# A fused three-block forward pass: pool gates and pool projections by turns, low parts on GpSimd, inverse sums stored as rows, memory's probabilities first

## The edit

Pool gates come ahead and then by turns with pool projections, in the order of the weight stream too; the index scores of query blocks 2 and 3 are split in halves between them, and the choosing is cut into other portions. Gate and projection are multiplied straight from PSUM, so the copy of the projection goes. From the second unit after the mixed one to the first after the last projection, GpSimd makes the low part of the weights. In the windows the inverse sums are turned on TensorE, copied to a row tile by VectorE, and stored from there. In memory attention the probabilities of heads 0 to 2 stand earlier in VectorE's and ScalarE's order, ahead of some feeds.

```diff
@@ -199,11 +200,21 @@
     return t.unsqueeze(2).to_broadcast([P, n, w])
 
 
+def low_by_gpsimd(m, u):
+
+    return m.unit.get(("mixed", 3), 0) + 2 <= u <= m.unit.get(("a", KD - 1), 0) + 1
+
+
+def split(m, s, u):
+
+    return s["unit_low" if low_by_gpsimd(m, u) else "unit_split"](u)
+
+
 def sync_program(e, m, s, n_units):
 
     for u in range(n_units):
         if u >= RING:
-            e.wait_ge(*s["unit_split"](u - RING))
+            e.wait_ge(*split(m, s, u - RING))
         e.dma_start(m.RAW[:, u % RING, :], m.ins["ws"][u]).then_inc(*s[f"raw{u % RING}"].add(u))
         if u < RING:
             for k in ((1,), (2, 3), (4, 5), (6, 7))[u]:
...
@@ -217,12 +228,16 @@
     e.wait_ge(*s["stored"](KD - 1))
 
 
-def gpsimd_program(e, m, s):
+def gpsimd_program(e, m, s, n_units):
 
     e.memset(m.UP[:, 0, 0:T], 0.0).then_inc(*s["zeros"].add())
     e.memset(m.ONES[:, :], 1.0).then_inc(*s["ones"].add())
     e.wait_ge(*s["rowed"]())
     e.dma_start(m.ins["scratch"], m.ROW[0:8, :].unsqueeze(1).to_broadcast([8, P, 384])).then_inc(*s["stored_rows"].add())
+    for u in range(m.unit.get(("mixed", 3), 0) + 2, m.unit.get(("a", KD - 1), 0) + 1 + 1):
+        e.wait_ge(*s["unit_hi"](u))
+        e.tensor_tensor(m.WL[:, u % RING, :], m.RAW[:, u % RING, :], m.WH[:, u % RING, :].bitcast(F32), ALU.subtract).then_inc(
+            *s["unit_low"].add(u))
     e.wait_ge(*s["stored_rows"]())
     e.dma_start(m.STRIP[:, :, :], m.ins["scratch"].rearrange("h p c -> h (p c)")[:, 127:127 + P * 383]
                 .rearrange("h (p c) -> p h c", c=383)[:, :, 0:256]).then_inc(*s["strip"].add())
...
@@ -239,9 +254,9 @@
 
         def weights(c, t):
 
-            e.wait_ge(*s["step"]("winweight", L, c, t))
-            e.dma_start(m.ins["weights"][L, c, t].rearrange("h q p -> p (h q)"), m.ST[:, 48 + 8 * t:56 + 8 * t],
-                        allow_slow_non_contiguous=True).then_inc(*s["weights"].add(L, c, t))
+            e.wait_ge(*s["moved"]("winweight", L, c, t))
+            e.dma_start(m.ins["weights"][L, c, t].rearrange("h q p -> (h q) p"), m.WROW[t][:, :]).then_inc(
+                *s["weights"].add(L, c, t))
             e.wait_ge(*s["weights"](L, c, t))
             if c:
                 e.wait_ge(*s["evened"]("win", L, c - 1, t))
...
@@ -438,16 +453,30 @@
             mm(psum[4][0:8, 0:384], m.PAR[0:32, Q_TAB:Q_TAB + 8], m.CON[0:32, C_HOT:C_HOT + 384], True, True).then_inc(
                 *s["rows"].add())
             emptied[4] = s["rowed"]()
+
+    def poolgate(j):
+        dense(A_hi, A_lo, KD, ("poolgate", j), "gated")
+
+    def pool_part(j):
+        dense(lambda k: m.BH[:, 4 + k, :], lambda k: m.BL[:, 4 + k, :], 4, ("a", j), "merged", more=j % 2 == 0,
+              need=lambda k: e.wait_ge(*s["lo"]("mixed", k)))
+
+    poolgate(0)
+    index_scores(2, (0, 1))
     for g in range(4):
         e.wait_ge(*s["lo"]("pooled", g))
         dense(lambda k: m.BH[:, g, :], lambda k: m.BL[:, g, :], 1, ("mixed", g), "lo", more=g < 3)
-    index_scores(2)
-    index_scores(3)
-    for j in range(KD):
-        dense(lambda k: m.BH[:, 4 + k, :], lambda k: m.BL[:, 4 + k, :], 4, ("a", j), "copied", more=j % 2 == 0,
-              need=lambda k: e.wait_ge(*s["lo"]("mixed", k)))
-    for j in range(KD):
-        dense(A_hi, A_lo, KD, ("poolgate", j), "gated")
+    index_scores(2, (2, 3))
+    poolgate(1)
+    index_scores(3, (0, 1))
+    pool_part(0)
+    pool_part(1)
+    index_scores(3, (2, 3))
+    for j in range(2, KD, 2):
+        poolgate(j)
+        poolgate(j + 1)
+        pool_part(j)
+        pool_part(j + 1)
 
 
     def query(h):
...
@@ -697,6 +726,14 @@
                         w.then_inc(*s["turned"].add("win", L, c, t, hh, b))
                         emptied[b] = s["copied"]("pwt", L, c, t, hh, b)
 
+        def win_weights(c, t):
+
+            b = m.bank["winweight", L, c, t] = next_bank()
+            e.wait_ge(*s["step"]("winweight", L, c, t))
+            free(b)
+            turn(psum[b][0:8, 0:P], m.ST[:, 48 + 8 * t:56 + 8 * t]).then_inc(*s["turned"].add("winweight", L, c, t))
+            emptied[b] = s["moved"]("winweight", L, c, t)
+
         def win_values(c, t):
             e.wait_ge(*s["copied"]("pwt", L, c, t, 0, 3))
             e.wait_ge(*s["copied"]("pwt", L, c, t, 1, 5))
...
@@ -759,6 +796,7 @@
             emptied[7] = s["chunked"]("y", L, c, g)
 
         def pair_end(c):
+            win_weights(c, 1)
             win_values(c, 1)
             chunk_out(c, 1)
...
@@ -784,6 +822,8 @@
             chunk_out(c, 0)
             zb = next_bank()
             gate_half(c, 1, 0, zb)
+            win_weights(c, 0)
+            place["tile"] += 1
             chunk_state(c, 0)
             gate_half(c, 1, 1, zb)
             win_turn(c, 1)
...
@@ -930,19 +970,27 @@
         if g == 0:
             e.wait_ge(*s["rows"]())
             copy(m.ROW[0:8, :], m.psum[4][0:8, 0:384], "rowed")
+
+    def pool_gate(j):
+        feed(m.unit["poolgate", j] + 3)
+        e.wait_ge(*s["gated"]("poolgate", j))
+        tanh(m.G[:, j, :], m.SQ[:, j % 2, :], "poolgate", j)
+
+    pool_gate(0)
+    relus(2, (0, 1))
     for g in range(4):
         e.wait_ge(*s["tile"]("mixed", g))
         copy(m.BH[:, 4 + g, :], bank("mixed", g), "hi", "mixed", g, scale=m.PAR[:, Q_PSCALE + g:Q_PSCALE + g + 1])
-    relus(2)
-    relus(3)
-    for j in range(KD):
-        e.wait_ge(*s["tile"]("a", j))
-        copy(m.G[:, j, :], bank("a", j), "copied", "a", j)
-        feed(m.unit["a", j] + 3)
-    for j in range(KD):
-        e.wait_ge(*s["gated"]("poolgate", j))
-        tanh(m.SQ[:, j % 2, :], m.SQ[:, j % 2, :], "poolgate", j)
-        feed(m.unit["poolgate", j] + 3)
+    relus(2, (2, 3))
+    feed(m.unit["mixed", 3] + 3)
+    pool_gate(1)
+    relus(3, (0, 1))
+    feed(m.unit["a", 0] + 3)
+    relus(3, (2, 3))
+    for j in range(2, KD):
+        pool_gate(j)
+        if j % 2:
+            feed(m.unit["a", j] + 3)
 
 
     def exponents(h):
...
@@ -1039,12 +1087,12 @@
     mem_exponents(0)
     feed(vm + 4)
     mem_exponents(1)
+    mem_probs_out(0)
     feed(vm + 5)
-    mem_probs_out(0)
-    feed(vm + 6)
     mem_exponents(2)
     mem_hi(0)
     mem_probs_out(1)
+    feed(vm + 6)
     mem_exponents(3)
     mem_hi(1)
     mem_probs_out(2)
...
@@ -1263,6 +1311,8 @@
 
         for u in range(fed[0], min(last + 1, n_units)):
             j = u % RING
+            if low_by_gpsimd(m, u):
+                continue
             e.wait_ge(*s["unit_hi"](u))
             e.tensor_tensor(m.WL[:, j, :], m.RAW[:, j, :], m.WH[:, j, :].bitcast(F32), ALU.subtract).then_inc(
                 *s["unit_split"].add(u))
...
@@ -1432,23 +1484,42 @@
         e.tensor_tensor(src[:, N0:N0 + 16], dst[:, N0:N0 + 16], U[:, N0:N0 + 16], ALU.subtract).then_inc(*step("pooled", g))
         after("pooled", g)
         low(m.BL[:, g, :], src[:, N0:N1], m.BH[:, g, :], "pooled", g)
+
+    def pool_gate(j):
+        e.wait_ge(*s["tile"]("poolgate", j))
+        if j > 1:
+            e.wait_ge(*s["tanhed"]("poolgate", j - 2))
+        e.tensor_tensor(m.SQ[:, j % 2, :], bank("poolgate", j), R0, ALU.mult).then_inc(*s["gated"].add("poolgate", j))
+
+    def pool_part(j):
+        e.wait_ge(*s["tanhed"]("poolgate", j))
+        e.wait_ge(*s["tile"]("a", j))
+        stt(m.G[:, j, :], m.G[:, j, :], 1.0, bank("a", j), ALU.add, ALU.mult).then_inc(*s["merged"].add("a", j))
+
+    pool_gate(0)
+    index_scores(2, (0, 1))
+    choose(1)
     for g in range(4):
         low(m.BL[:, 4 + g, :], bank("mixed", g), m.BH[:, 4 + g, :], "mixed", g,
             scale=m.PAR[:, Q_PSCALE + g:Q_PSCALE + g + 1])
-    feed(m.unit["mixed", 3] + 3)
-    index_scores(2)
-    index_scores(3)
-    for i in range(4):
-        choose(7)
-        feed(m.unit["mixed", 3] + 4 + i)
-    for j in range(KD):
-        t = j % 2
-        e.wait_ge(*s["tile"]("poolgate", j))
-        e.tensor_tensor(m.SQ[:, t, :], bank("poolgate", j), R0, ALU.mult).then_inc(*s["gated"].add("poolgate", j))
-        feed(m.unit["poolgate", j] + 2)
-        e.wait_ge(*s["tanhed"]("poolgate", j))
-        stt(m.G[:, j, :], m.SQ[:, t, :], 1.0, m.G[:, j, :], ALU.add, ALU.mult).then_inc(*step("pool part", j))
-        choose(3)
+    choose(1)
+    index_scores(2, (2, 3))
+    choose(2)
+    pool_gate(1)
+    index_scores(3, (0, 1))
+    choose(2)
+    pool_part(0)
+    pool_part(1)
+    index_scores(3, (2, 3))
+    for j in range(2, KD, 2):
+        choose(4)
+        pool_gate(j)
+        choose(4)
+        pool_gate(j + 1)
+        choose(2)
+        pool_part(j)
+        choose(1)
+        pool_part(j + 1)
     choose(48)
     e.wait_ge(*s["strip"]())
...
@@ -1603,22 +1674,22 @@
 
     feed(vm + 3)
     mem_logits(0)
+    mem_normalise(0)
     feed(vm + 4)
     mem_logits(1)
     for t in range(2):
         e.wait_ge(*s["tile"]("vm", t))
         e.tensor_scalar(m.vM[:, t, :], bank("vm", t), ST[:, 48 + t:49 + t], None, ALU.mult, ALU.bypass).then_inc(
             *s["scaled"].add("vm", t))
+    mem_probs_out(0)
+    mem_normalise(1)
```

(45 more changed lines are left out.)

## The computation

```python
n_sel = min(TOPK_MAX, S // 4)                              # 128 keys of each query
score = einsum(relu(q_idx . k_idx * idx_scale), w_idx * w_scale)
_, sel = top_k(where(causal, score, -inf), n_sel)
a = pool_mixer(u_pool, pool_w, pool_scale) @ w_proj_pool
b = sparse_attention(q, k, v, sel, rel_bias_table) @ w_proj_attn
merged = sigmoid(g_pool) * a + sigmoid(g_attn) * b         # then @ w_out, norm, add
p = softmax(q_mem . k_mem * MEM_HEAD_DIM ** -0.5)          # memory: 4 heads, 256 rows
attn = sliding_window_attention(q, k, v, sinks) * silu(z_attn)
y = ssd_chunked(xs, dt, a, bm, cm)                         # 4 chunks of 128, decays exp(a_cs[l] - a_cs[s])
x = layer_norm(ALPHA * x + concat(attn, gated_norm(y)) @ w_out)
```

## Where the time went without the edit

| | before |
|---|---|
| median of three runs | 1717.35 us |
| profiled execution: time, span | 1719.21 us, 1717.9 us |
| TensorE products busy | 1643.6 us (96%) |
| VectorE busy | 1086.1 us (63%) |
| ScalarE busy | 709.2 us (41%) |
| GpSimd busy | 50.3 us (3%) |
| mean granted TensorE clock | 0.984 |

### Its profile

The page is one execution under the profiler, slowest core; times in us unless marked ns, Lnnn a source line. Parts: engine busy times, 40 slices in busy tenths (PEclk is TensorE's granted clock), DMA queues, the critical chain, the costliest instruction groups (busy, mean ns, idle before and its releaser), DMA issues.

```text
span 1717.9 us, 21027 instructions
## 1 busy us (share of the span) xinstructions
PE 1643.6 (96%) x8260; PEld 1332.2 (78%) x8260; DVE 1086.1 (63%) x1779; ACT 709.2 (41%) x1331; POOL 50.3 (3%) x74
## 2 busy tenths in 40 slices
PE   9799999999899999999999999999999999999996
PEld 7577777888677888888877878787787888778785
DVE  5689774457667555542267777766458777765735
ACT  4322442354353222222234466654226356664413
POOL 0000000000000000000000011100000001110000
PEclk9889999999999999999999999999999999999998
DMA  5422112232212222233313244432222325442211
GB/s 215 86 86 74 62 50 99 98 110 99 74 58 82 94 98 98 99 113 108 106 65 112 80 91 98 90 87 86 98 74 75 110 80 99 87 86 81 86 62 49
DMA packets 44658, 154.91 MB, mean 90 GB/s; under 512 B 6168, under 2 KB 6296, under 8 KB 44432
## 3 DMA queue, kind: packets, MB, share of 16 engines
q1 hardware_dynamic: 38736, 136.88, 25.4%
q0 software_dynamic: 5392, 15.34, 5.1%
q10 hardware_dynamic: 432, 1.35, 0.2%
HBM read 149.74 MB, written 3.80 MB: 89 GB/s over the span
## 4 chain that ended last, share of the span: by engine, by line
PE 69%; DVE 16%; ACT 8%; DMA 5%; issue 2%; another core or an unknown queue 0%; ACTq 0%; DVEq 0%
PE bank L286 20%; PE bank L291 20%; PE bank L289 20%; PE bank L330 8%; DMA A<-decay_rows 4%; DVE WL L1267 2%; ACT PW L1158 2%; ACT MX L1176 2%; DVE SC L1405 2%; PE bank L334 2%; DVE T L1403 2%; DVE XS L1281 1%; DVE G L1281 1%; DVE AL L1281 1%; ACT MX L1181 1%
## 5 line engine op out<-in xcount | busy, mean ns | idle before, releaser
L286 PE MATMUL bank<-AH,WH 128*128 128x512 f32 (+1 forms) x1368 | 547.5, 400 | 11.0 <-DVE WL L1267 4.9
L289 PE MATMUL bank<-AH,WL 128*128 128x512 f32 (+1 forms) x1368 | 535.2, 391 | 0.0
L291 PE MATMUL bank<-AL,WH 128*128 128x512 f32 (+1 forms) x1368 | 512.1, 392 | 1.0 <-DVE AL L1281 1.0
L1267 DVE TENSOR_TENSOR WL<-RAW,WH 128x1024 fp32r<-128x1024 f32 x252 | 306.9, 1221 | 187.8 <-ACT WH L855 187.8
L855 ACT ACTIVATE WH<-RAW 128x1024 fp32r<-128x1024 f32 x252 | 264.1, 1051 | 170.8 <-PE bank L286 170.5
L286 PEld LDWEIGHTS bank<-AH,WH 128*128 128x128 f32 (+1 forms) x1368 | 256.4, 187 | 76.3 <-issue 11.4
L291 PEld LDWEIGHTS bank<-AL,WH 128*128 128x128 f32 (+1 forms) x1368 | 255.9, 187 | 58.0 <-DVE AL L1281 1.8
L289 PEld LDWEIGHTS bank<-AH,WL 128*128 128x128 f32 (+1 forms) x1368 | 256.7, 188 | 55.9 <-issue 3.1
L286 PE MATMUL bank<-OH,WH 128*128 128x512 f32 x256 | 103.7, 405 | 8.3 <-DVE TCV L1281 3.8
L289 PE MATMUL bank<-OH,WL 128*128 128x512 f32 x256 | 101.0, 394 | 0.0
L291 PE MATMUL bank<-OL,WH 128*128 128x512 f32 x256 | 95.5, 394 | 0.0
(11 more groups left out here) (276 smaller groups left out, 2169.2 us busy)
## 6 DMA issues: line engine op xcount, KB each, us to landing
RAW<-ws_dram SPq DMA_DIRECT2D x252, 512.0 KB, 3.2
A<-decay_rows POOLq DMA_DIRECT2D x16, 512.0 KB, 6.7
SUMS<-weight_rows POOLq DMA_DIRECT2D x16, 128.0 KB, 3.7
WSP<-weight_rows POOLq DMA_DIRECT2D x16, 128.0 KB, 3.0
out_dram<-X SPq DMA_DIRECT2D x8, 256.0 KB, 2.0
X<-x_dram SPq DMA_DIRECT2D x7, 256.0 KB, 7.1
bias_rows<-ROW POOLq DMA_DIRECT2D x1, 1536.0 KB, 34.4
STRIP<-bias_rows POOLq DMA_DIRECT2D x1, 1024.0 KB, 6.1
```

The source lines that it names most:

```text
L286: w = e.matmul(o, wh, hi(k), start=k == 0, stop=False, skip_group_check=True)
L289: w = e.matmul(o, wl, hi(k), start=False, stop=False, skip_group_check=True)
L291: w = e.matmul(o, wh, lo(k), start=False, stop=k == nk - 1, skip_group_check=True)
L1267: e.tensor_tensor(m.WL[:, j, :], m.RAW[:, j, :], m.WH[:, j, :].bitcast(F32), ALU.subtract).then_inc(*s["unit_split"].add(u))
```

## Timing with the edit

The edit saved 1.2% of the run time.

The kernel after takes 1695.18 us (median of four runs, 1692.88 to 1696.38), the kernel before 1717.49 us beside it: a ratio of 0.9877, 95% interval [0.986, 0.9894]. It is faster by 1.2%, some 21 us; the forecast was 1702, between 1688 and 1716. The chips of the experiments give the kernel before slightly different times, so runs are compared by their ratios to it, and microseconds "off" are worked out from these ratios.

A forecast was written before the change was run, and what follows sets the result against it. The prediction took TensorE to set the kernel's end. Gains of 9 us in the mixer, 3.5 in memory and 3 in the windows, about 15.5 us off, gave 1702 us, 1688 to 1716 eight times in ten.

The forecast's parts named there:

- Windows: In the windows, row stores shorten GpSimd's queue, which also brings the decays, so TensorE waits less; net 3 us.
- Mixer: In the mixer, low parts given to GpSimd and gates over early waits bring back 9 of about 26 us.
- the new stall at the end: In the mixer, 9 of 48 choosing rounds left to the end make TensorE wait some 7 us.
- The clock behind the stall: In the mixer, TensorE's clock would perhaps be lower after the late wait of some 7 us; no separate size.
- The strongest way to the other side: In the mixer, slow GpSimd holds up VectorE, 1.3 us per low part: 16 us lost, about 1727 us; slower: 0.09.
- Memory: In memory attention, probabilities made before the low parts come earlier, cutting TensorE's 7.3 us of waits; worth 3 to 4 us.

## Afterwards

### Why the prediction was right, and where it was wrong

The time lies inside the stated range, 7 us under the middle. Of the three terms that were added up, memory's was about right; the mixer's was too large and came about in another way than forecast; and the windows', the largest in fact, was taken for the smallest, for a reason that the runs refute. That the sum came near is in part luck: one term too large and one too small.

**Main cause.** The inverse sums stored as rows give the largest part. With the row stores alone in the kernel before it takes 0.9944 of its time, 9.6 us less. With memory's new order alone it takes 0.9976, 4.1 us less. With the whole change but the low parts put back on VectorE, 5.7 us of the 21 are lost. What is left over for the new order of the mixer is 21.1 - 9.6 - 4.1 - 5.7 = 1.7 us (21.1 is 1.23% of 1717.49), within the uncertainty of these runs.

**Windows: wrong step, and mis-sized, 3 us for 9.6.** The step was that the old store keeps GpSimd's queue occupied, which issues the decays late. In the trace before, the decays are issued as soon as their tile is free; what was late is the landing, 12.6 us where a load alone takes 6.6, when the store in single elements starts 0.9 us behind it. ScalarE waited 25.1 us for these loads, TensorE up to 6.8 us for the sums that ScalarE made behind them, and three of the loads, of 12.6 to 13.1 us, stand in the chain of 1400 to 1520 us. With the old store kept, but made to wait until the decays had landed, all loads land within 7.0 us, these waits are gone, and the kernel is 4.6 us faster although GpSimd's queue is blocked later than before.

The Trainium skill, "DMA: Bandwidth & Descriptors", section "Queues, rings and completion order", says that a DMA engine goes round its queues packet by packet and drains a whole packet of one queue before it turns to the next; its section "Rules for kernel authors" says that a transfer whose last dimension is not contiguous becomes one descriptor per element. The traces fit both and show neither by itself: 4 KB in single elements took some 10 us to land (3 us as rows), and a packet of the weight stream, on another queue, had 0.90 us of recorded time beside such a store, 0.19 us beside a store of rows.

The prediction read 3.6 us of TensorE's waits for CEX (the decays of the carried state) as the price; that wait fell to 1.4 us, and the new turn brought one of 1.6. The stronger row was ScalarE's 25.1 us of waits for the decays, with the 4% of the whole chain that the page of the profile gave to their loads. The other half of the 9.6 us is located, not explained. With the old store held back until the decays had landed, the windows of the first layer run as fast as with the rows; in the second layer two steps from chunk to chunk are longer, by 5.1 us together, and in these VectorE stands 3.0 and 4.6 us until within 2 us of the store's landing, released by nothing that the trace names. Late weight units were not seen to cost anything: made late by spare stores of the old kind beside the row stores, they left the time at 0.9947 where the rows alone had 0.9944.

**Mixer: 9 us forecast, 5 in the pair of traces, about 7 left over by the timed runs (5.7 + 1.7), and not by the step named.** As forecast, VectorE was what held TensorE, and GpSimd's low parts took 13.4 us from it (11 parts, for about 12 and 14.6 us). The step that failed is that gates laid over the early waits, and VectorE relieved, leave TensorE less idle: from 60 us to the last attention logits it was without a product for 19.2 us before and 20.2 after. The early waits did fall (17.2 to 8.5 us), with 3.5 us of 7.1 left for the mixed tile's bank, but the new stall at the end, put at some 7 us, was 10.8, and took all of it back. What was gained is the time of the same products, 170.9 us before and 165.0 after, at granted clocks of 0.91, 1.00 and 0.83 in the three stretches of 40 us from 60 to 180 us where they were 0.74, 0.91 and 1.00. Some of this differs from run to run: with the row stores alone, whose mixer is the old one, the products took 167.5 us. The clock behind the stall fell as feared: the first eight logits took 4.63 us, 2.43 before. The prediction had the clock in its sum, at some 8 us, but as the smaller part of what was to be had. With the low parts back on VectorE TensorE was without a product for 23.8 us, so the new order by itself adds waits and GpSimd's help takes 3.6 us of them off.

The term that was missing is what GpSimd costs VectorE: operations on two SBUF operands or of one SBUF operand without PSUM took up to 2.35 us where they take 0.29, 9 us in all, and were back at 0.29 when GpSimd did no arithmetic. The Trainium skill, "GPSIMD Engine Reference", section "Key points", says that GpSimd shares its SBUF interfaces with VectorE and contends with instructions that have two SBUF inputs or use a two-port mode. The trace agrees, and shows that the 96 `max` and `match_replace` instructions, 52.8 us of the stage, were not touched (558 and 543 ns, 559 and 542 before).

**The strongest way to the other side did not come.** It was that GpSimd is slow and holds up VectorE, on TensorE's path, by 1.3 us for each low part. GpSimd is slow, 2.44 us to VectorE's 1.22, and does hold VectorE up, but by 9 us where it saves 13.4, and TensorE waited for no unit of GpSimd's: it needs a unit only every 5.6 us (24 products at 0.235 us).

**Memory: right, 3 to 4 us forecast, 4.1 timed (1 to 7 by the interval), 6.8 in the traces up to the output products.** TensorE's three waits for probabilities, 7.3 us, are gone; a wait of 0.7 us before the first turn and one of 1.2 us for the turned probabilities came in their place. What was not counted is the clock behind the longest wait of 5.1 us: the eight turns after it took 1.97 us, and 1.23 us without it, and the granted clock of 430 to 460 us rose from 0.94 to 1.00.

### What to carry to other kernels

A small store in single elements is priced by what is in flight beside it, not by its bytes or its queue: look at the landing times of all loads around it, spread (minimum, median, maximum), and either turn the data so that rows are contiguous or keep the store away from loads that an engine is about to wait for. Here the second way gave half of what the first did. When arithmetic goes to GpSimd to relieve VectorE, count on the loss for VectorE's SBUF-only instructions that run beside it, and prefer stretches in which VectorE works from PSUM or on instructions that the trace shows untouched. An order that fills an early wait should be checked for what it leaves to the end: 9 rounds of choosing left behind became a stall of 10.8 us, and TensorE's idle time as a whole did not fall. Add up waits and product time apart before and after, over the same products, to see which of them gave the gain.

### What was not expected of the hardware

A store of 4 KB in 1024 elements held up the loads in flight beside it by 6 to 7 us: decays 12.6 us instead of 6.6, weight units 10.6 us in the median instead of 3.3. VectorE stood 3.0 to 4.6 us, five times in three traces with such stores of the inverse sums, until within 2 us of the store's landing; why is not shown. Single VectorE instructions of 0.29 us took 2.35 us beside GpSimd, nearly the 2.4 us of one GpSimd instruction, while others in the same stretch lost nothing.
